# Weight slots of a hybrid attention layer, each loaded by four interleaved DMAs of 32 partitions

### What does this kernel compute?

```python
def hybrid_layer(x, ...):
    h = rmsnorm(x, norm_g)
    proj = h @ w_in                      # 2048 x (1088+4096+2048+16+1024+6144)
    (c_q, c_kv, k_rope, z_a, u_b, z_b, q_c, k_c, v_c, gate_lr, z_c, gates) = jnp.split(proj, ...)
    y_a = mla_branch(c_q, c_kv, k_rope, ..., mla_w_uq, mla_w_ukv, cos, sin) * jax.nn.silu(z_a)
    y_b = pool_branch(u_b, pool_w, pool_scale) * jax.nn.silu(z_b)
    y_c = gla_branch(q_c, k_c, v_c, gate_lr, ...) * jax.nn.silu(z_c)
    ys = jnp.stack([y_a, y_b, y_c], axis=2)
    p = jnp.einsum('bsnw,nwd->bsnd', ys, w_branch)
    g = jax.nn.sigmoid(gates.reshape(B, S, N_BRANCH, D) + b_merge)
    return x + jnp.sum(g * p, axis=2) @ w_out
# then a final rmsnorm
```

### Which lines change?

Each slot is issued as four DMAs in a loop. Part g has the partitions g, g+4, g+8, ... (32 of them), on both sides. All four parts add to the slot's semaphore, and TensorE waits for the sum of the four.

```diff
+PARTS = 4
...
                 dst, src = ring[:, PLACE[s]:PLACE[s] + kts * cols], source[name]
-                if name in PAIRED:
-                    sp.dma_start(dst, src[:, k]).then_inc(slot_landed[s % LANDINGS], 16)
-                else:
-                    sp.dma_start(dst.rearrange("p (t n) -> p t n", t=kts), src[:, k * kts:(k + 1) * kts]).then_inc(slot_landed[s % LANDINGS], 16)
+                for g in range(PARTS):
+                    to, of = dst[g::PARTS], src[g::PARTS]
+                    if name in PAIRED:
+                        sp.dma_start(to, of[:, k]).then_inc(slot_landed[s % LANDINGS], 16)
+                    else:
+                        sp.dma_start(to.rearrange("p (t n) -> p t n", t=kts), of[:, k * kts:(k + 1) * kts]).then_inc(slot_landed[s % LANDINGS], 16)
...
-                pe.wait_ge(slot_landed[s % LANDINGS], 16 * (s // LANDINGS + 1))
+                pe.wait_ge(slot_landed[s % LANDINGS], 16 * PARTS * (s // LANDINGS + 1))
```

### What did one profiled run look like?

How to read it: one execution, slowest core, us unless ns; L and a number is a source line. 1 busy time by engine, 2 the same in 40 slices (tenths; PEclk the granted TensorE clock), 3 DMA queues, 4 the chain that set the end, 5 groups by cost and what they waited for, 6 DMA issues and landing times.

```text
span 500.6 us, 4898 instructions; the slowest of 8 cores (498.1 to 500.6 us)
## 1 busy us (share of the span) xinstructions
PE 328.9 (66%) x2250; PEld 151.6 (30%) x2250; DVE 37.6 (8%) x84; ACT 38.2 (8%) x71; POOL 30.9 (6%) x79
## 2 busy tenths in 40 slices
PE   0799966674665253694637654799999555556455
PEld 0754433331321120231332111377748210001001
DVE  0230000002100000000100000330012001010000
ACT  3200300002000000100000000360000000000000
POOL 0288100000000000000000000000000000000000
PEclk9999999889777577787955567778888767556568
DMA  8999999999999999999999999999899999999992
GB/s 249 326 331 337 338 322 344 332 345 342 338 321 334 340 331 342 335 343 338 342 341 338 347 339 333 320 331 341 320 269 319 343 339 336 333 346 333 348 315 103
DMA packets 15655, 162.99 MB, mean 326 GB/s; under 512 B 1657, under 2 KB 3070, under 8 KB 8718
## 3 DMA queue, kind: packets, MB, share of 16 engines
q1 hardware_dynamic: 15008, 162.27, 96.7%
q10 hardware_dynamic: 626, 0.40, 0.3%
HBM read 162.41 MB, written 0.26 MB: 325 GB/s over the span
## 4 chain that ended last, share of the span: by engine, by line
DMA 48%; PE 28%; issue 20%; DVE 1%; ACT 1%; SPq 1%; POOL 0%; POOLq 0%; DVEq 0%; ACTq 0%
DMA ring<-w_in_dram 38%; PE bank L566 7%; PE bank L426 5%; DMA ring<-mla_w_uv_dram 5%; DMA ring<-mla_w_uq_dram 3%; PE bank L394 3%; PE bank L366 2%; DMA x_tok<-x_dram 2%; PE bank L346 2%; PE bank L399 1%; PE bank L562 1%; PE bank L420 1%; PE bank L382 1%; PE bank L506 1%; PE bank L539 1%
## 5 line engine op out<-in xcount | busy, mean ns | idle before, releaser
L426 PE MATMUL bank<-ring,h_own 128*32 128x512 f32 x384 | 75.0, 855 | 0.0
L420 PE MATMUL bank<-h_all,ring 128*16 128x256 f32 x32 | 14.4, 546 | 80.0 <-DMA ring<-w_in_dram 80.0
L394 PE MATMUL bank<-ring,h_all 128*128 128x512 f32 x64 | 37.6, 671 | 17.6 <-DMA ring<-w_in_dram 16.5
L566 PE MATMUL bank<-h_all,ring 128*128 128x256 f32 x128 | 37.2, 456 | 0.0
L625 PE MATMUL bank<-ring,h_all 128*32 128x512 f32 x112 | 22.5, 944 | 16.3 <-DMA ring<-w_out_dram 15.8
L426 PEld LDWEIGHTS bank<-ring,h_own 128*32 128x32 f32 x384 | 21.7, 152 | 37.7 <-issue 37.0
L566 PEld LDWEIGHTS bank<-h_all,ring 128*128 128x128 f32 x128 | 28.6, 229 | 6.8 <-issue 1.9
L420 PEld LDWEIGHTS bank<-h_all,ring 128*16 128x16 f32 x32 | 2.0, 103 | 89.4 <-DMA ring<-w_in_dram 82.0
L422 PE MATMUL bank<-ring,h_own 128*32 128x256 f32 x128 | 25.9, 559 | 0.0
L346 PE MATMUL bank<-ring,yaT 128*32 128x512 f32 x64 | 13.4, 982 | 14.5 <-DMA ring<-w_branch_dram 14.5
L346 PE MATMUL bank<-ring,ycT 128*32 128x512 f32 x64 | 13.7, 999 | 11.8 <-DMA ring<-w_branch_dram 11.8
(11 more groups left out here) (188 smaller groups left out, 253.3 us busy)
## 6 DMA issues: line engine op xcount, KB each, us to landing
ring<-w_in_dram SPq DMA_DIRECT2D x16, 3592.0 KB, 24.3
ring<-w_in_dram SPq DMA_DIRECT2D x16, 2080.0 KB, 25.2
ring<-w_branch_dram SPq DMA_DIRECT2D x12, 2048.0 KB, 24.8
ring<-w_in_dram SPq DMA_DIRECT2D x16, 1024.0 KB, 18.1
ring<-w_out_dram SPq DMA_DIRECT2D x7, 2048.0 KB, 27.7
ring<-mla_w_uq_dram SPq DMA_DIRECT2D x4, 768.0 KB, 16.2
x_tok<-x_dram SPq DMA_DIRECT2D x2, 1024.0 KB, 8.6
ring<-mla_w_ukT_dram SPq DMA_DIRECT2D x1, 2048.0 KB, 26.8
```

The costliest lines, as they stand in the source:

```text
L394: mm(bank[tb], tokens, w[:, LORA:2 * LORA], start=first, stop=end)
L420: mm(bank[LR_BANK][0:G_RANK, 0:SEQ], w[:, 0:G_RANK], hT[:, kt, :], start=first, stop=end)
L426: last = mm(bank[GATE_BANKS[n]][group(j), :], h_own[:, kt, :], w[:, at:at + NCOL], start=first, stop=end)
L566: last = mm(bank[K_BANKS[h]][:, 0:SEQ], w[:, t, LORA + h * G_DK:LORA + (h + 1) * G_DK], hT[:, kt, :], start=kt == 0, stop=kt == KT - 1)
```

### What were the times without the change?

| What | Value |
|---|---|
| Time, median of 2 runs | 502.6 us (501.29 to 503.91) |
| Profiled execution: time, span | 502.43 us, 500.6 us |
| Spans of the eight cores | 498.1 to 500.6 us |
| TensorE matmul busy | 328.9 us (66%) |
| VectorE, ScalarE, GpSimd busy | 37.6, 38.2, 30.9 us |
| DMA packets, bytes, mean rate | 15655, 162.99 MB, 326 GB/s |
| of the packets, under 512 bytes | 1657 |
| The SyncE queue's packets, share of 16 engines | 15008, 96.7% |

### Faster or slower?

The kernel now needs 0.8% more time.

The changed kernel takes 506.0 us (median of 11 runs, 504.89 to 507.97) against 502.85 us (10 runs, 500.66 to 503.91). The ratio is 1.008 with a 95% interval of 1.006 to 1.010: slower by 3.15 us between the medians and by about 4 us between the means, within 2%. The profiled execution has a span of 504.2 us.

A forecast was written before the change was run, and what follows sets the result against it. The prediction took the stream of weights to bound the kernel, with bytes, rows and order unchanged and the added issues off the path. It added 2 us for fixed DMA costs to 502.6, about 505 us, between 495 and 523 us.

The forecast's parts named there:

- forecast of no change: Whole kernel: 505 us, between 495 and 523 us, with chance 0.62 for within 2% of the time before.
- The stream of weights sets the end: TensorE idles 80.0 us at `g` and 16.5 us at `a` slots for DMAs; engines always busy at 330 to 340 GB/s.
- 237 more issues of 0.33 to 0.53 us lie off the path: SyncE's queue: 1.0 to 1.6 us more per slot, off the path, as it mostly waits, one to three slots ahead.
- A fixed cost for each DMA, between nothing and 0.10 us: On the DMA stream: the 237 added DMAs add between nothing and 24 us, taken as 2 us.
- two stretches, at 329 and 340 GB/s: Stretches with 1 MB DMAs around the landing of `qk` (329) and `vc` (340), against 340 with 3.6 MB DMAs.
- weights of 1 to 9: Weighing of the two readings of the fixed cost, up to 24 us against nothing, to add 2 us.
- 3,800 small packets: Semaphore increments of the added DMAs, some 16 each, beside the 15,655 packets of before.
- Slower, 526 us, by 0.10 us for each added DMA: Small packets and gaps between short DMAs hold up each engine; chance 0.25 for slower by over 2%.
- Faster, 490 us, through another order in memory: Rows four apart raise the stream's rate a few per cent above 338 GB/s; chance 0.13 for faster by over 2%.

### Why the forecast of no change held, and which steps of it were off

**The outcome has two causes.** 505 us were forecast and 506.0 measured, against 502.85 before; by the means the change made the kernel slower by 0.8%, 4 us.

- The first is a packet on every DMA engine for every added DMA, its semaphore increment: 237 x 9.0 ns = 2.1 us, on engines whose packets already fill 97% of the span. With the slot `pool` and the four slots `uq` put back to one DMA each, 222 of the 237 remained and the kernel was 2.3 us slower than before (ratio 1.0046, 1.0024 to 1.0068; 2.0 us by packets). The weights themselves came no slower: on one chip their packets took 478.5 us of each engine in that run, and 478.6 us with every slot whole. That small packets lie on the path was seen with every slot whole and three tiny DMAs behind each of the 74 other slots: 666 small packets on each engine, 6.0 us by their own time, and 9.4 us slower. Why it was 9.4 and not 6.0 is open, so 9 ns for each is a lower bound there.
- The second is a hole in the stream: at 135 to 170 us the rate fell from 334 to 314 GB/s (mean of the cores). SyncE needed 18.9 us (mean of the cores) to issue the 16 parts of `uq` where the four whole slots had needed 13.0, and so issued the next 2 MB slot 4.3 us late (157.4 against 153.1 us). With only the five slots of `pool` and `uq` in parts the kernel lost 1.4 us (ratio 1.0029, 0.9998 to 1.0060), and with them whole but three tiny DMAs behind each it lost 1.5 us (1.0030, 1.0002 to 1.0057). In both the 2 MB slot was issued at 153 us, against 150.9 with these slots whole and nothing behind them. So it is the issues and not the order of the rows. Its price is the less certain of the two, as both intervals reach down to about no loss; the lateness and the drop from 337 to 326 and 329 GB/s in that stretch are clear.

**The stream of weights sets the end: right.** TensorE's largest wait is for the same slots after as before (81.9 and 80.0 us in total), and where the stream's rate fell, to a mean of 228 GB/s with the large slots in eight parts and of 215 with parts of 32 adjacent partitions, the time rose to 730 and 759 us.

**237 more issues of 0.33 to 0.53 us lie off the path, as SyncE mostly waits: wrong in two ways.** Back to back, and with partitions four apart, an issue took 0.59 us. And a share of idle time doesn't say where the slack is. At `pool` and `uq` SyncE was already slow: the first `uq` behind `pool` took 5.8 us to issue on core 0 before the change, and only 6.9 us of waiting (mean of the cores) were left before the next large slot. The 18 added issues from the `g` slot ahead of `pool` to the last `uq` took 10.5 us, more than that. The slots there are also small: 0.79 MB, 2.3 us at 338 GB/s, against 4 x 0.59 = 2.4 us for the four issues. SyncE issued in order, so the large slot behind them paid. The Trainium skill, "DMA: Bandwidth & Descriptors", section "Issuing engines are not separate DMA queues", calls the sequencer's time to initiate a DMA "usually small relative to the DMA itself"; for the parts of `uq`, 0.20 MB each, an issue of 0.59 us was as long as their bytes take at 338 GB/s, 0.6 us.

**A fixed cost for each DMA, between nothing and 0.10 us, weighed to 2 us in all: the sum was near, its way was luck.** The forecast read two stretches, at 329 and 340 GB/s, as the bounds of a cost of up to 24 us; what was measured is 9 ns on each engine for an added DMA, a tenth of the upper bound. The weights of 1 to 9 that made 2 us of it came from no row, and of the 4 us that the change cost, the part by SyncE's issues was in no term. A count times a time would have given the packets' part: 3,800 small packets were foreseen, and the trace of before had 1,402 of them for each core, at 9.0 ns, so 3,792 / 16 x 9 ns = 2.1 us could be read before the change was made. The Trainium skill, "DMA: Bandwidth & Descriptors", section "Anatomy of one DMA — SWDGE (gpsimd) path", holds that the semaphore's write is essentially free, about a cycle; here, where SyncE issues, its packet takes 9.0 ns on each engine, and the measurement decides. The Trainium skill, "DMA: Bandwidth & Descriptors", section "Measured (HBM→SBUF, 128 partitions, SWDGE, issued from GpSimd)", has about 10.5 ns for each of the packets of a 4 KB transfer, and the 9.0 ns here are near that.

**Slower, 526 us, by 0.10 us for each added DMA: did not come**, as the price of an added DMA was 9 ns on each engine and not 100, or 17 ns (4 us / 237) with all that the change cost.

**Faster, 490 us, through another order in memory: did not come.** The mean rate was 326 GB/s before and 323 after, and the packets of 28,736 bytes took as long with every fourth row as whole, 1,336 ns on one chip. But the partitions of a part could have mattered greatly in the other direction, which was not among the forecast's ways: with 32 adjacent partitions in each part, and the same DMAs and bytes, the kernel took 759.14 us. That the change took every fourth partition is what kept it cheap.

### What carries over to other kernels?

Price a split by packets and by issues: the time of a small packet (here 9 ns by itself, up to 14 ns as it was paid) times those added on each DMA engine, and, stretch by stretch, the issuing engine's time for a slot beside the time its bytes need. Where the split makes the first longer than the second, and by more than the issuing engine's wait before the next large transfer, that transfer is late. And if DMAs must be cut by partitions, keep in each the spread of the whole: here partitions four apart cost 0.8%, 32 adjacent ones over 50%.

### What did the runs show of the hardware?

- Which partitions one DMA has set its rate. Parts of 32 adjacent partitions: 759.14 us at a mean of 215 GB/s. Parts of 16, eight apart: 730.12 us, about 215 GB/s while they land. Parts of 32, four apart: 323 GB/s. This holds although the next parts, on other partitions, were already queued: with adjacent partitions SyncE issued the parts 0.42 us apart (median). The rows read in memory changed together with the partitions written, and no run parts the two. The Trainium skill, "SBUF — State Buffer", section "Door 1: The DMA port swizzle (why `[64,N]` ≈ `[32,N]`)", explains it by 16 ports picked by certain bits of the partition's number: by its formula 32 adjacent partitions, or 16 that are eight apart, reach 8 ports (its asymptote for 8 is about 218 GB/s), and 32 that are four apart reach all 16. The runs agree with that to some 2%.
- An issue of SyncE took 0.33 us alone (whole slots) and 0.47 us with partitions four apart, and there 0.59 us when it followed another at once; with 32 adjacent partitions it took 0.31 and 0.42 us. The first one behind `pool`, whose DMA has 1,024 rows of 1 KB, took 5.8 us on core 0.
- A packet of 4 bytes takes 9.0 ns of an engine's time, in the kernels with whole slots or with parts four partitions apart, and 16 ns in the two with adjacent partitions or with 16 that are eight apart.
